# Eight products for a third chunk, token sums on VectorE, and kept rows multiplied one stage later

**Trace summary.** One profiled execution on the slowest core, in us unless ns is written; L12 is line 12 of the kernel. 1 busy time (PEld: TensorE's weight loads), 2 busy tenths in 40 slices (PEclk: granted clock), 3 DMA queues, 4 the chain that ended last, 5 costly groups with the idle time before them and its releaser, 6 DMA issues.

```text
span 1524.9 us, 30410 instructions
## 1 busy us (share of the span) xinstructions
PE 1365.9 (90%) x11764; PEld 1303.8 (86%) x11764; DVE 1057.9 (69%) x1639; ACT 701.8 (46%) x1180; POOL 390.3 (26%) x357
## 2 busy tenths in 40 slices
PE   4899987889897688999999999997985999999996
PEld 4899966656697678999999889997975899999995
DVE  4533258764657889538985788896679983599746
ACT  1311152334432566416663446893445662377524
POOL 2000031122055321011103538363643200111054
PEclk8899998889998899999999999998987999999998
DMA  9632287668630243365633312222613424654311
GB/s 319 208 110 57 84 270 257 221 236 282 220 105 13 50 104 79 96 148 110 135 83 105 111 42 84 87 67 66 173 15 76 104 68 119 132 128 112 96 39 57
DMA packets 234628, 185.52 MB, mean 122 GB/s; under 512 B 9719, under 2 KB 205052, under 8 KB 234372
## 3 DMA queue, kind: packets, MB, share of 16 engines
q1 hardware_dynamic: 208448, 160.13, 34.0%
q0 software_dynamic: 25920, 23.72, 8.2%
q10 hardware_dynamic: 140, 0.09, 0.0%
HBM read 178.35 MB, written 5.63 MB: 121 GB/s over the span
## 4 chain that ended last, share of the span: by engine, by line
PE 44%; DVE 21%; ACT 4%; issue 1%; POOL 0%; ACTq 0%; DVEq 0%; POOLq 0%
PE ps L3322 21%; PE ps L3163 15%; PE ps L3172 4%; DVE wlo L2257 3%; PE ps L3192 3%; DVE gn L2481 2%; DVE UL L2488 1%; DVE wlo L2249 1%; DVE xc L2721 1%; DVE hb L2579 1%; DVE tL L2555 1%; DVE rstd L2454 1%; DVE xc L2756 1%; DVE raw L2267 1%; DVE xc L2755 1%
## 5 line engine op out<-in xcount | busy, mean ns | idle before, releaser
L1326 ACT ACTIVATE whi<-raw 128x512 fp32r<-128x512 f32 x280 | 177.6, 634 | 119.1 <-DVE raw L2267 58.1
L2257 DVE TENSOR_TENSOR wlo<-raw,whi 128x512 fp32r<-128x512 f32 x280 | 203.8, 728 | 15.8 <-ACT whi L1326 5.5
L1313 ACT ACTIVATE whi<-raw 128x1408 fp32r<-128x1408 f32 (+3 forms) x64 | 101.3, 1583 | 243.1 <-PE ps L3163 187.9
L3322 PE MATMUL ps<-UH,whi 128*128 128x260 f32 x640 | 182.7, 286 | 1.0 <-DVE hb L2572 1.0
L3322 PE MATMUL ps<-UL,whi 128*128 128x260 f32 x640 | 182.8, 286 | 0.0
L3322 PE MATMUL ps<-UH,wlo 128*128 128x260 f32 x640 | 182.1, 285 | 0.0
L3322 PE MATMUL ps<-tH,whi 128*128 128x260 f32 x480 | 140.6, 293 | 42.1 <-ACT ps L1513 22.9
L956 POOL DMA_DIRECT2D raw<-in_w_ffn_in x40 | 51.8, 1321 | 427.7 <-DMA raw<-in_w_ffn_in 425.4
L2249 DVE TENSOR_TENSOR wlo<-raw,whi 128x1408 fp32r<-128x1408 f32 (+3 forms) x64 | 131.3, 2051 | 35.2 <-ACT whi L1313 33.3
L3322 PE MATMUL ps<-tH,wlo 128*128 128x260 f32 x480 | 139.1, 290 | 0.0
L3322 PE MATMUL ps<-tL,whi 128*128 128x260 f32 x480 | 138.9, 289 | 0.0
(11 more groups left out here) (550 smaller groups left out, 3588.3 us busy)
## 6 DMA issues: line engine op xcount, KB each, us to landing
raw<-in_w_ada SPq DMA_DIRECT2D x96, 512.0 KB, 6.7
raw<-in_w_ffn_in SPq DMA_DIRECT2D x88, 512.0 KB, 5.1
raw<-in_w_in_even SPq DMA_DIRECT2D x24, 512.0 KB, 4.8
raw<-in_w_ffn_out SPq DMA_DIRECT2D x32, 384.0 KB, 4.1
raw<-in_w_ffn_in POOLq DMA_DIRECT2D x40, 256.0 KB, 4.6
raw<-in_w_ffn_out SPq DMA_DIRECT2D x32, 320.0 KB, 3.3
raw<-in_w_in_odd SPq DMA_DIRECT2D x20, 512.0 KB, 4.6
raw<-in_w_out_odd SPq DMA_DIRECT2D x16, 320.0 KB, 3.6
```

Source lines behind the costliest of these rows:

```text
L1313: ins = nc.scalar.activation(whi[w][:, 0:f], raw[c % NRAW][:, 0:f], ACT.Identity)
L1326: nc.scalar.activation(seven_block(b)[0], seven_source(c, b), ACT.Identity).then_inc(seven_hi, 1)
L2257: v.tensor_tensor(low, seven_source(c, b), high.bitcast(F32), ALU.subtract).then_inc(seven_lo, 1)
L3322: ins = T.matmul(out, wt[:, k], x, start=(b in (0, 1) and k == 0 and wt is wh and x is xh), stop=(k == 3 and wt is wl_), skip_group_check= ...
```

**Old kernel.**

- median of 3 runs: 1526.42 us (1519.88 to 1531.9)
- profiled execution, its own time: 1526.53 us
- its span: 1524.9 us
- TensorE matmuls busy: 1365.9 us, 90%
- VectorE busy: 1057.9 us, 69%
- ScalarE busy: 701.8 us, 46%
- GpSimd busy: 390.3 us, 26%
- DMA: 185.52 MB, 122 GB/s

**Task.**

```python
def ffn(u, li):
    gate, up = jnp.split(u @ w_ffn_in[li], 2, axis=-1)
    return (jax.nn.silu(gate) * up) @ w_ffn_out[li]
...
xp = post_norm(xp, yp, mod_p[2], li, 0)
up = xp * (1.0 + mod_p[4]) + mod_p[3]
xp = post_norm(xp, ffn(up, li), mod_p[5], li, 1)
```

**Modification.** The third chunk of `fi00` and `fi10` runs with eight products like an ordinary chunk; the seven-product form starts with the fourth. The four token sums move from GpSimd to VectorE. GpSimd multiplies the kept rows by `rstd` as the output stage goes on (two at the end of the input stage), and ScalarE's scaling of them follows there; the residual then waits for each row by itself. GpSimd issues all of the stage's weight sums ahead of that. One token buffer moves, and the third chunk uses the first chunks' buffers for its results.

```diff
-    split_seven = [st[f"fi{l}{hf}"].chunks[c] for l in range(2) for hf in range(2) for c in range(2 * (1 - hf), 11)]
+    split_seven = [st[f"fi{l}{hf}"].chunks[c] for l in range(2) for hf in range(2) for c in range(3 * (1 - hf), 11)]
...
                 turn_of = 0
+            if c in (st["fi00"].c0 + 2, st["fi10"].c0 + 2):
+                turn_of = 1
             slot_of[c], holder[c] = turn_of, held[turn_of]
...
-        ts += [at(f"ts{i + 1}", [P, 4, HT], off * HTB) for i, off in enumerate((9, 2, 6))]
+        ts += [at(f"ts{i + 1}", [P, 4, HT], off * HTB) for i, off in enumerate((9, 4, 6))]
...
-            if s.name[3] == "0" and c < 3:
+            if s.name[3] == "0" and c < 4:
...
             def ffn_sums(r):
 
-                n0, n1 = st[f"fi{r // 2}0"].chunks, st[f"fi{r // 2}1"].chunks
+                s, f = st[f"fi{r // 2}0"], st[f"fo{r // 2}0"]
+                n1 = st[f"fi{r // 2}1"].chunks
+                weight_sum(s.chunks[3])
                 if r == 2:
                     pool.wait_ge(stored, 16 * stores[0])
                 gn_samples(r, 0)
                 gn_samples(r, 1)
-                link(pool.tensor_tensor(db, B9[:, r + 1, 4:8, 0], B9[:, r + 1, 0:4, 0], ALU.subtract))
-                weight_sum(n0[2])
-                weight_sum(n0[3])
-                token_sum(r, 0)
-                token_sum(r, 1)
-                token_sum(r, 2)
-                token_sum(r, 3)
+                pool.tensor_tensor(db, B9[:, r + 1, 4:8, 0], B9[:, r + 1, 0:4, 0], ALU.subtract).then_inc(gs_ready, 1)
+                settled(pool, gs_ready)
+                for n in s.chunks[4:]:
+                    weight_sum(n)
                 pool.wait_ge(us_lo, 2 * r + 2)
                 pool.wait_ge(rstd_ready, 2 * r + 2)
                 pool.wait_ge(ulo_ready, 8 + 16 * (r + 1))
                 for t in range(KD):
-                    if t < KD - 1:
-                        weight_sum(n0[4 + t])
+                    wait_filled(pool, s.g0 + 2 * (8 + t) + 1 if t < 2 else f.g0 + t - 2)
                     keep_normalized(t)
                 for n in n1:
...
-                    wait_filled(act, st[f"fi{l}0"].g0 + 3)
+                    wait_filled(act, st[f"fi{l}0"].g0 + 5)
...
                     if hf == 0:
-                        if l == 0:
-                            hi7(ch[2], 0)
+                        link(nc.scalar.activation(sml[:, 12:13], epsc[:], ACT.Silu))
+                        hi(ch[2])
                         silu_of(s, 0, k0)
-                        if l == 1:
-                            hi7(ch[2], 0)
-                        hi7(ch[2], 1)
                         token_high(l, 0)
                         high_h(s, 0, k0)
+                        hi7(ch[3], 0)
+                        hi7(ch[3], 1)
                         silu_of(s, 1, k0 + 1)
                         token_high(l, 1)
-                        hi7(ch[2], 2)
                         high_h(s, 1, k0 + 1)
-                        hi7(ch[2], 3)
-                        copy_product(s, 2, k0 + 2, 0)
-                        copy_product(s, 2, k0 + 2, 1)
+                        hi7(ch[3], 2)
+                        hi7(ch[3], 3)
                         token_high(l, 2)
-                        hi7(ch[2], 4)
-                        copy_product(s, 2, k0 + 2, 2)
-                        hi7(ch[2], 5)
-                        hi7(ch[2], 6)
-                        token_high(l, 3)
-                        for b in range(5):
-                            hi7(ch[3], b)
+                        silu_of(s, 2, k0 + 2)
+                        hi7(ch[3], 4)
                         hi7(ch[3], 5)
-                        silu_first(s, 2)
-                        silu_second(s, 2)
                         first = 3
                     for c in range(first, s.n):
                         k = k0 + c
...
-                            keep(2 * l, c - 3)
+                        if hf == 0 and c == s.n - 1:
+                            keep(2 * l, 0)
+                        if hf == 0 and c == first:
+                            token_high(l, 3)
                         if n is not None:
...
                     for c in range(s.n):
+                        if hf == 0 and c < KD - 1:
+                            keep(2 * l, c + 1)
...
                 x = xT[:, t]
-                if t == 0 and r >= 1:
+                if r % 2 == 1:
+                    dve.wait_ge(x_ready, 8 * (r - 1) + t + 1)
+                elif t == 0 and r >= 1:
                     dve.wait_ge(x_ready, 8 * r)
                 wait_filled(dve, g)
...
+            def token_sum(l, i):
+
+                g0, g1 = gn[0][:], gn[1][:]
+                first = st[f"fi{l}0"].g0
+                if i == 0:
+                    dve.wait_ge(gs_ready, 3 * l + 3)
+                    ins = v.tensor_tensor(ts[0][:], g1[:, 0:4], g0[:, 0:4], ALU.subtract)
+                elif i == 1:
+                    wait_filled(dve, first + 1)
+                    ins = v.tensor_tensor(ts[1][:], g1[:, 4:8], ts[0][:], ALU.subtract)
+                elif i == 2:
+                    wait_filled(dve, first + 3)
+                    ins = v.tensor_tensor(ts[2][:], g1[:, 4:8], g1[:, 0:4], ALU.subtract)
+                else:
+                    ins = v.tensor_tensor(ts[3][:], g0[:, 4:8], ts[1][:], ALU.subtract)
+                ins.then_inc(t_sum, 1)
+                settled(dve, t_sum)
+
...
                     if hf == 0:
-                        if l == 0:
-                            lo7(ch[2], 0)
+                        token_sum(l, 0)
+                        lo(ch[2])
                         gated_h(s, 0, k0)
-                        if l == 1:
-                            lo7(ch[2], 0)
-                        lo7(ch[2], 1)
-                        difference(ch[2], 0)
-                        difference(ch[2], 1)
                         token_low(l, 0)
+                        token_sum(l, 1)
                         low_h(s, 0, k0)
+                        lo7(ch[3], 0)
                         gated_h(s, 1, k0 + 1)
-                        token_low(l, 1)
-                        lo7(ch[2], 2)
-                        difference(ch[2], 2)
-                        low_h(s, 1, k0 + 1)
-                        lo7(ch[2], 3)
-                        token_low(l, 2)
-                        lo7(ch[2], 4)
-                        lo7(ch[2], 5)
-                        lo7(ch[2], 6)
-                        token_low(l, 3)
-                        add12(s, 2)
-                        add22(s, 2)
-                        lo7(ch[3], 0)
                         lo7(ch[3], 1)
                         difference(ch[3], 0)
                         difference(ch[3], 1)
+                        token_low(l, 1)
+                        low_h(s, 1, k0 + 1)
+                        token_sum(l, 2)
                         lo7(ch[3], 2)
+                        token_sum(l, 3)
                         difference(ch[3], 2)
+                        token_low(l, 2)
                         lo7(ch[3], 3)
-                        gated_first(s, 2)
                         lo7(ch[3], 4)
                         first = 3
                     for c in range(first, s.n):
                         k = k0 + c
                         n = ch[c + 1] if c + 1 < s.n else None
-                        if c > 0:
+                        if c == first and hf == 0:
+                            gated_h(s, c - 1, k - 1)
+                            lo7(ch[c], 5)
+                            lo7(ch[c], 6)
+                            low_h(s, c - 1, k - 1)
+                        elif c > 0:
                             gated_second(s, c - 1)
                             lo7(ch[c], 5)
                             lo7(ch[c], 6)
...
                         add12(s, c)
+                        if c == first and hf == 0:
+                            token_low(l, 3)
                         if n is not None:
                             lo7(n, 2)
...
                     first_two_by_halves(s, 2 * l)
-                    seven_products(s, 2, tokens_new=l)
-                    c0 = 3
+                    products(s, 2, UH, UL)
+                    seven_products(s, 3, tokens_new=l)
+                    c0 = 4
```

More of the change, by code:

```diff
@@ L1579, in ffn @@
                         copy_product(s, c, k, 2)
-                        if hf == 0:
-                            keep(2 * l, c - 3)
+                        if hf == 0 and c == s.n - 1:
+                            keep(2 * l, 0)
+                        if hf == 0 and c == first:
+                            token_high(l, 3)
                         if n is not None:
```

**After the run.** New time over old: 0.9723, so faster.

The changed kernel takes 1481.62 us (median of 4, 1479.19 to 1486.42) beside 1523.15 us for the kernel before in the same comparison: 41.5 us less, ratio 0.9723 with a 95% interval of 0.967 to 0.9775. The profiled execution took 1479.19 us, its span is 1477.5 us, with TensorE busy for 92% of it.

The account below looks back on a forecast made before the run. TensorE sets the end but starves for VectorE in each layer's first feed-forward input stage. 28 us less 5 and 1, plus 2, gives 24 us per layer, twice 48 us: 1479 us, range 1468 to 1498.

Parts of the forecast that it names:

- TensorE starves for VectorE in this stage: First feed-forward input stage, first layer: 120 us for 761 matmuls, a loss of 29 us, with VectorE busy 69.9 of 79 us.
- 0.1195 us a matmul: Rate of the next stage, 753 matmuls in 90.0 us, taken for the input stage's 768 matmuls: 91.8 us.
- kept rows fit into the output stage: Kept rows go to the output stage, where both engines have room; 1 us per layer left for it.
- The terms for one layer: Per layer: 28 us less in the input stage, minus 5 and 1 us, plus 2 us: 24 us.
- lose 28 us: First feed-forward input stage: 768 matmuls in 91.8 us instead of 120 us, per layer.
- 5 us for waits: Allowance per layer for waits on the second token operands in the fourth chunk.
- A faster start: Low parts of the normalisation, freed from the token sum, gain 2 us per layer.
- the doubling: The 24 us of one layer counted for both layers: 48 us.
- the 11.5 us of full third chunk as cover: Input stage: 96 matmuls, 11.5 us, needing no token sums, occupy TensorE while VectorE prepares the sums.
- only part of what loads VectorE: Input stage: GpSimd gets in VectorE's way; one token sum takes 3.4 us there, each of eight kept rows 1.76 us.
- The chance of no gain: Kept rows stall VectorE and next weights in the output stage, first seven-product chunk stays late: 1530 us; slower overall given 0.01.

**Why the prediction was right, and which of its terms were not.**

**The main cause.** The kernel became faster because GpSimd stopped holding VectorE up in the layer's first feed-forward input stage, where TensorE lives from hand to mouth on weights that VectorE splits. The kept rows' multiplications did most of it. With those multiplications put back into the input stage the changed kernel took 1505.47 us, 23.9 us more than its 1481.62; with the kept rows moved and GpSimd's weight sums issued ahead, but nothing else changed, the old kernel took 1498.48 us, 24.4 us less than 1522.83. While GpSimd multiplies, a VectorE product of two SBUF tensors takes 2.49 us in place of 0.43. The Trainium skill, "SBUF — State Buffer", section "Who interferes with whom", says that such an instruction contends with a GpSimd instruction that reads SBUF; the trace agrees.

**The forecast of 1479 us** met 1481.62 us. It said that TensorE starves for VectorE in this stage, that the next stage's 0.1195 us a matmul is what the stage can reach, and that kept rows fit into the output stage for about 1 us. All three hold. Behind its first 30 us the stage now reaches 586 matmuls in 70 us, 0.1195 us each. In the output stage TensorE was busy for 62.5 of 62.5 us both before and after; there a multiplication lasts 1.32 us, and stretches only a small addition of VectorE from 0.17 to 0.36 us, with some 4.8 us of idle time of VectorE per chunk. Part of the closeness is luck: the forecast took 48 us off 1526.42 us, and the measured gain is 41.5 us off 1523.15 us, so a start 3.3 us lower hides half of the 6.5 us that were missing.

**The terms for one layer** came to 24 us, and layer one gave 24.9. The stage was to lose 28 us, less 5 us for waits. It lost 21 (120 to 99 us), as the waits cost 7.2 us: 99 less the 91.8 us of 768 matmuls at 0.1195. TensorE stood idle for 4.2 us; in the 5 us behind the gap the granted clock was 0.55 and 27 matmuls passed where 44 do, some 2 us more. The forecast priced the wait near enough and left out what the clock costs after it. It also expected the wait on the token sums' operands. TensorE waited for ScalarE's copy of a product, and ScalarE for a gated product that stood behind low parts of tokens and weights in VectorE's list. A faster start was put at 2 us and gave 3.9 (36.3 to 32.4 us, the first two chunks), since low parts of tokens no longer wait for a token sum on GpSimd: with the sums back on GpSimd the first two chunks took 36.3 us again.

**The step that failed** is the doubling: the gain of one layer was counted twice. Layer two gave 18.6 us. Its third chunk was given the weight buffer of the second chunk, so ScalarE waited 6.0 us to split it, and TensorE 4.5 us after that, with the granted clock at 0.50 behind the gap; in layer one the first two chunks keep their weights in buffers of their own. With the buffers of the first two chunks of layer two exchanged ScalarE's wait was 0.27 us and layer two took 5.8 us less, a gain of 24.4 us. The diff showed this: the line that picks the buffer names both layers, and only one of them keeps its first two chunks elsewhere.

**The shares were not what the words suggested.** The forecast stressed the 11.5 us of full third chunk as cover, and called GpSimd only part of what loads VectorE. With the third chunk back at seven products the kernel took 1488.62 us, 7.0 us more than the change: real, but less than a third of what the kept rows did. Most of the wait of 9 us that it was to cover came from GpSimd too: without the full chunk, but with the kept rows and token sums off GpSimd, it was 2.1 us. Putting the token sums on VectorE, 5 us of its time per layer, was worth 1.8 us in total, within the uncertainty: 4.3 us in layer one and nothing in layer two. There VectorE stood idle for 7.7 us waiting for ScalarE, with the sums behind that wait in its list; on GpSimd the sums run during it. That the two cancel is read from the traces and was not tested with the buffers exchanged. Put back one at a time, the three parts cost 23.9, 7.0 and 1.8 us, 32.7 of the 41.5; the rest goes with more than one of them and was not taken apart.

**The chance of no gain** (kept rows stalling the output stage, 1530 us) did not come about: in the changed kernel no wait of TensorE shows between 560 and 700 us, where layer one's kept rows are multiplied.

**What to carry to other kernels.**

Before giving GpSimd elementwise work beside a busy VectorE, count it as time of both: in the input stage six multiplications of 1.74 us each made VectorE's instructions 1.7 us longer on average. The place for such work is a stage in which VectorE has slack; here moving it by one stage gave 24 us with no instruction saved. When an extra chunk is slipped in front of a pipeline, check for each layer which buffer it inherits and when its last user ends.

**What the runs showed of the hardware that was not expected.**

- GpSimd's hold on VectorE costs less than in proportion when it is shorter. Half of each multiplication (1.22 us instead of 1.73) cost 9.2 us, the whole 23.9. In the two layers' stretches of the traces it is 11.4 against 28.3 us. That VectorE had some 0.9 us to spare in a chunk (9.1 of TensorE's 10.0 us) fits the direction, but not the size: a hold of 1.7 us, less 0.9, in 16 chunks is an estimate of 13 us. In layer one whole rows made TensorE wait 10.0 us longer and the stretch 13.2 us longer. Why the waits grew by more than the estimate stays open.
- The same multiplication lasts 1.32 us in the output stage, beside VectorE's instructions that read PSUM and run at their full speed of 0.75 us, and 1.83 us in the input stage. The instructions that start GpSimd's weight sums (1.3 us each) hold nothing: in the changed kernel one ran from 538.32 us, a product of two SBUF tensors began at 539.34 and took 0.43 us, and no such product exceeds 0.432 us.
- A gap of 4.0 us in TensorE's work was followed by 5 us in which the granted clock read 0.55; in the 5 us before the gap it read 1.00.
